# Inverse roots from Sqrt on ScalarE and a reciprocal on VectorE, in a two-block transformer on one core

**Profile.** One profiled execution on the slowest core, in us unless ns is written; L12 is line 12 of the kernel. 1 busy time (PEld: TensorE's weight loads), 2 busy tenths in 40 slices (PEclk: granted clock), 3 DMA queues, 4 the chain that ended last, 5 costly groups with the idle time before them and its releaser, 6 DMA issues.

```text
span 2781.3 us, 42822 instructions
## 1 busy us (share of the span) xinstructions
PE 2565.7 (92%) x17783; PEld 2334.5 (84%) x17783; DVE 1702.6 (61%) x2794; ACT 1414.8 (51%) x2437; POOL 204.0 (7%) x223
## 2 busy tenths in 40 slices
PE   3699999999998999999999989889999899997987
PEld 2689998999986888888888868778889599995587
DVE  6867667777867765676666655544554556653254
ACT  2346556554455554555455466656654465443253
POOL 0011111100001000000000021111100200001101
PEclk7889999999999999999999989999999899997698
DMA  9966666689874876786676523333335245551032
GB/s 317 378 203 206 191 197 202 207 264 301 289 229 144 236 216 192 223 239 182 191 190 191 173 91 126 108 100 98 130 122 167 61 149 170 180 170 61 1 122 76
DMA packets 506592, 493.16 MB, mean 177 GB/s; under 512 B 15063, under 2 KB 480366, under 8 KB 506126
## 3 DMA queue, kind: packets, MB, share of 16 engines
q1 hardware_dynamic: 506398, 490.42, 56.6%
HBM read 488.28 MB, written 2.10 MB: 176 GB/s over the span
## 4 chain that ended last, share of the span: by engine, by line
PE 79%; DVE 7%; ACT 7%; DMA 2%; issue 2%; POOL 1%; SPq 1%; DVEq 0%; ACTq 0%
PE bank L462 17%; PE bank L445 14%; PE bank L447 14%; PE bank L446 14%; PE bank L464 9%; DVE acc L1505 2%; DMA araw<-in_w_ada_dram 2%; PE bank L937 2%; ACT L1009 1%; ACT L1010 1%; ACT wh L986 1%; POOL X L2143 1%; DVE wl L1475 1%; PE bank L850 1%; DVE t L1832 1%
## 5 line engine op out<-in xcount | busy, mean ns | idle before, releaser
L1475 DVE TENSOR_TENSOR wl<-wraw,wh 128x512 fp32r<-128x512 f32 x1464 | 1021.5, 703 | 894.0 <-ACT wh L986 891.5
L986 ACT ACTIVATE wh<-wraw 128x512 fp32r<-128x512 f32 x1464 | 915.8, 630 | 1149.0 <-PE bank L447 749.0
L445 PE MATMUL bank<-ah,wh 128*128 128x272 f32 (+1 forms) x3488 | 1034.8, 297 | 36.5 <-DVE wl L1475 16.7
L447 PE MATMUL bank<-ah,wl 128*128 128x272 f32 (+1 forms) x3488 | 1007.2, 289 | 0.0
L446 PE MATMUL bank<-al,wh 128*128 128x272 f32 (+1 forms) x3488 | 1003.0, 288 | 0.0
L445 PEld LDWEIGHTS bank<-ah,wh 128*128 128x128 f32 x3488 | 668.9, 192 | 59.4 <-issue 26.6
L446 PEld LDWEIGHTS bank<-al,wh 128*128 128x128 f32 x3488 | 668.0, 192 | 4.1 <-issue 1.2
L447 PEld LDWEIGHTS bank<-ah,wl 128*128 128x128 f32 x3488 | 667.7, 191 | 0.0
L462 PE MATMUL bank<-pair,wh 128*128 128x512 f32 x1408 | 495.5, 396 | 8.6 <-DVE pair L1573 5.3
L464 PE MATMUL bank<-pair,wl 128*128 128x256 f32 x1408 | 395.9, 281 | 0.0
L462 PEld LDWEIGHTS bank<-pair,wh 128*128 128x128 f32 x1408 | 265.7, 189 | 70.6 <-DVE pair L1573 9.3
(11 more groups left out here) (317 smaller groups left out, 2246.7 us busy)
## 6 DMA issues: line engine op xcount, KB each, us to landing
araw<-in_w_ada_dram SPq DMA_DIRECT2D x192, 512.0 KB, 5.1
wraw<-in_w_ffn_in_dram SPq DMA_DIRECT2D x176, 512.0 KB, 5.3
wraw<-in_w_in_dram SPq DMA_DIRECT2D x74, 1024.0 KB, 6.2
wraw<-in_attn_w_in_dram SPq DMA_DIRECT2D x48, 1024.0 KB, 5.2
wraw<-in_gla_w_in_dram SPq DMA_DIRECT2D x48, 1024.0 KB, 5.3
wraw<-in_w_ffn_out_dram SPq DMA_DIRECT2D x40, 1024.0 KB, 5.4
wraw<-in_w_out_dram SPq DMA_DIRECT2D x16, 1024.0 KB, 7.6
wraw<-in_attn_w_out_dram SPq DMA_DIRECT2D x16, 1024.0 KB, 5.3
```

The costliest lines, as they stand in the source:

```text
L445: pe.e.matmul(out(j), wh, ah(kt), start=first(j, i), stop=False, skip_group_check=True)
L447: m = pe.e.matmul(out(j), wl, ah(kt), start=False, stop=last(j, i), skip_group_check=True)
L986: act.e.activation(k.wh[:, s % RING, :], src, ACT.Copy).then_inc(k["high_made"], 1)
L1475: dve.e.tensor_tensor(k.wl[:, r, :], src, k.wh[:, r, :].bitcast(F32), ALU.subtract).then_inc(k["low_made"], 1)
```

**Old kernel.**

| what | value |
|---|---|
| time, median of 3 runs (lowest to highest) | 2783.78 us (2778.62 to 2784.27) |
| the profiled execution: its time, its span | 2782.63 us, 2781.3 us |
| PE busy | 2565.7 us, 92% of the span |
| DVE busy | 1702.6 us, 61% |
| ACT busy | 1414.8 us, 51% |
| chain that ended last, by engine | PE 79%, DVE 7%, ACT 7%, DMA 2%, issue 2% |
| PE busy in 1640 to 2000 us, nine windows of 40 us added | 325.3 us of 360 us |
| granted TensorE clock in 1840 to 1880 and 1880 to 1920 us | 0.85, 0.89 |

**Task.**

```python
def rmsnorm(t, gain):
    y = t32 * lax.rsqrt(jnp.mean(t32 * t32, axis=-1, keepdims=True) + EPS)
...
def first_block(...):
    h = rmsnorm(x, g_pre_mix[l]) * (1.0 + scale1) + shift1
    ...                                        # sliding window attention, HGRN2 recurrence
    o_h = rmsnorm(o_h, hg_norm[l])             # per head of 128
    ...
    x = x + gate1 * rmsnorm(y, g_post_mix[l])
    h = rmsnorm(x, g_pre_ffn[l]) * (1.0 + scale2) + shift2
    ...                                        # gated feed-forward
    x = x + gate2 * rmsnorm(y, g_post_ffn[l])

def attention_mixer(h, w_in, q_norm, k_norm, w_out, ang_row, ang_col):
    proj = h @ w_in
    ...
    q = apply_axial_rope(rmsnorm_2(q, q_norm), ang_row, ang_col)   # 16 heads of 128
    k = apply_axial_rope(rmsnorm_2(k, k_norm), ang_row, ang_col)   # 8 heads of 128
    ...                                        # softmax attention
    return (o * jax.nn.silu(gate)) @ w_out

def gla_mixer(...):
    ...                                        # chunked gated linear attention, both directions
    o = rmsnorm_2(o, o_norm)                   # 4 heads of 512
    return (o * jax.nn.silu(g_out[:, pad:])) @ w_out
```

**Change tried.** An inverse root was Ln and then Exp on ScalarE. It becomes one Sqrt on ScalarE and, on VectorE, a reciprocal in place just before the first use. This holds for all 8 residual-stream roots, the 24 head roots of attention, the two roots of the recurrence's output (128x1024 each, whose reciprocal is cut in four of 128x256) and the root of the last mixer (4 tiles of 128x272). The squares and gained copies of the 24 heads move from two slots in the next unit to the end of their own unit, and some softmax steps are laid at other distances.

```diff
@@ -858,7 +858,7 @@
     for g in range(8):
         a = A2 + A2_GAP * g
         steps += [(a, tokens, (g,))] + [(a + x, scores, (g, n)) for n, x in enumerate(SCORES2)]
-        steps += [(a + x, weights, (g, j)) for j, x in enumerate((11, 12, 14))]
+        steps += [(a + 11 + j, weights, (g, j)) for j in range(3)]
         steps += [(a + 15, meta, (g,)), (a + 16, values, (g, 0)), (a + 17, values, (g, 1))]
     for at, do, args in sorted(steps, key=lambda x: x[0]):
         yield s0 + at
@@ -1003,16 +1003,9 @@
     k.act.e.activation(k.sq[:, i % 4, 0:src.shape[-1]], src, ACT.Square).then_inc(k["squares_made"], 1)
 
 
-def act_inverse_root(k, dst, sums, n):
-
-    act = k.act
-    act.after(act.step(act.e.activation(dst, sums, ACT.Ln, bias=k.col[:, 0:1], scale=1.0 / n)))
-    return act.e.activation(dst, dst, ACT.Exp, scale=-0.5)
-
-
 def act_root(k, dst, n):
 
-    act_inverse_root(k, dst[:, 0:n], k.b(6, n), D).then_inc(k["root_made"], 1)
+    k.act.e.activation(dst[:, 0:n], k.b(6, n), ACT.Sqrt, bias=k.col[:, 0:1], scale=1.0 / D).then_inc(k["root_made"], 1)
 
 
 def act_start(k):
@@ -1176,7 +1169,8 @@
     act.e.activation(k.qk[:, 0, :], q, ACT.Square).then_inc(k["oh_squared"], 1)
     yield at + 68
     act.wait_ge(k["oh_summed"], hf + 1)
-    act_inverse_root(k, k.qk[:, 1, :], k.bank[:, 2:4, :].rearrange("p a b -> p (a b)"), P).then_inc(k["oh_root_made"], 1)
+    act.e.activation(k.qk[:, 1, :], k.bank[:, 2:4, :].rearrange("p a b -> p (a b)"), ACT.Sqrt, bias=k.col[:, 0:1],
+                     scale=1.0 / P).then_inc(k["oh_root_made"], 1)
 
 
 def act_mixers(k):
@@ -1293,32 +1287,34 @@
 
 
 def act_attn_in(k):
-    act, u0 = k.act, k.unit["attn_in"]
+    act, u0, tile = k.act, k.unit["attn_in"], k.proj2
     for c, u in enumerate(ATTN_IN_ORDER):
         act_unit(k, u0 + c)
-        if u >= 16:
-            act.wait_ge(k["attn_in_evicted"], c + 1)
-            x = flat(k.proj2[:, 2 * u:2 * u + 2, :])
+        act.wait_ge(k["attn_in_evicted"], c + 1)
+        if u < 12:
+            gain = k.vec[:, 1, 52:53] if u < 8 else k.vec[:, 1, 53:54]
+            for j in range(2):
+                i = ROPED[u] - 2 + j
+                if i >= 4:
+                    act.wait_ge(k["heads_summed"], i - 3)
+                act.e.activation(k.sq[:, i % 4, :], tile[:, 2 * u + j, :], ACT.Square).then_inc(k["heads_squared"], 1)
+                if i >= 4:
+                    act.wait_ge(k["head_crossed"], i - 3)
+                act.e.activation(k.t4[:, i % 4, :], tile[:, 2 * u + j, :], ACT.Copy,
+                                 scale=gain).then_inc(k["heads_gained"], 1)
+        elif u >= 16:
+            x = flat(tile[:, 2 * u:2 * u + 2, :])
             act.e.activation(x, x, ACT.Silu).then_inc(k["gates_made"], 1)
 
 
 def act_attention2(k):
     act, scale, s0 = k.act, P ** -0.5, 8 * k.unit["attn_in"]
-
-    def squares(n, j):
-        e, u = ROPE2[n]
-        i, tile = 2 * n + j, k.proj2[:, 2 * u + j, :]
-        act.wait_ge(k["attn_in_evicted"], e + 1)
-        act.wait_ge(k["heads_summed"], i - 3) if i >= 4 else None
-        act.e.activation(k.sq[:, i % 4, :], tile, ACT.Square).then_inc(k["heads_squared"], 1)
-        act.wait_ge(k["head_crossed"], i - 3) if i >= 4 else None
-        act.e.activation(k.t4[:, i % 4, :], tile, ACT.Copy,
-                         scale=k.vec[:, 1, 52:53] if u < 8 else k.vec[:, 1, 53:54]).then_inc(k["heads_gained"], 1)
 
     def root(i):
         act.wait_ge(k["heads_summed"], i + 1)
         act.wait_ge(k["head_made"], i - 1) if i >= 2 else None
-        act_inverse_root(k, k.rsh[:, i % 2, :], k.b(4), P).then_inc(k["head_root_made"], 1)
+        act.e.activation(k.rsh[:, i % 2, :], k.b(4), ACT.Sqrt, bias=k.col[:, 0:1],
+                         scale=1.0 / P).then_inc(k["head_root_made"], 1)
 
     def tokens(g):
         u = g % 2
@@ -1349,12 +1345,11 @@
 
     steps = []
     for n, (e, u) in enumerate(ROPE2):
-        steps += [(8 * e + 9, squares, (n, 0)), (8 * e + 11, squares, (n, 1))]
         steps += [(8 * e + 17, root, (2 * n,)), (8 * e + 21, root, (2 * n + 1,))]
     for g in range(8):
         a = A2 + A2_GAP * g
         steps += [(a + 1, tokens, (g,))] + [(a + x + 2, exps, (g, n)) for n, x in enumerate(SCORES2)]
-        steps += [(a + 12, weights, (g, 0)), (a + 15, weights, (g, 2)), (a + 16, meta, (g,))]
+        steps += [(a + 12, weights, (g, 0)), (a + 14, weights, (g, 2)), (a + 16, meta, (g,))]
     for at, do, args in sorted(steps, key=lambda x: x[0]):
         yield s0 + at
         do(*args)
@@ -1432,7 +1427,7 @@
         yield
     act.wait_ge(k["head_sums_made"], 4)
     sums = proj[:, 0:8:2, :]
-    act_inverse_root(k, sums, sums, 512).then_inc(k["head_sums_made"], 1)
+    act.e.activation(sums, sums, ACT.Sqrt, bias=k.col[:, 0:1], scale=1.0 / 512).then_inc(k["head_sums_made"], 1)
 
 
 def act_finish(k):
@@ -1519,6 +1514,12 @@
     dve.wait_ge(k["mod_taken"], taken)
     dve.after(dve.step(dve.e.scalar_tensor_tensor(out=dst[:, :], in0=k.mod[:, lo:lo + 16], scalar=plus, in1=g,
                                                   op0=ALU.add, op1=ALU.mult)))
+
+
+def dve_reciprocal(k, ap, sem, value):
+    dve = k.dve
+    dve.wait_ge(sem, value)
+    dve.after(dve.step(dve.e.reciprocal(ap, ap)))
 
 
 def dve_start(k):
@@ -1549,7 +1550,7 @@
         dve_ada(k, step)
     for s in range(RING):
         dve_split(k, s)
-    dve.wait_ge(k["root_made"], 1)
+    dve_reciprocal(k, k.rs[:, 0:S], k["root_made"], 1)
     dve_first_mods(k, 0)
 
 
@@ -1753,8 +1754,12 @@
         m = dve.e.tensor_copy(sc[hi, :, 256 * i + 64:256 * i + 128], cp[hi, :, i, :])
     m.then_inc(k["within_placed"], 1)
     rs = k.qk[:, 1, :]
-    yield at + 71
-    dve.wait_ge(k["oh_root_made"], hf + 1)
+    for h in range(4):
+        yield at + 70 + h
+        dve.wait_ge(k["oh_root_made"], hf + 1)
+        m = dve.step(dve.e.reciprocal(rs[:, h * S:(h + 1) * S], rs[:, h * S:(h + 1) * S]))
+    yield at + 75
+    dve.after(m)
     dve.e.tensor_tensor(q, q, rs, ALU.mult).then_inc(k["oh_normed"], 1)
     yield at + 77
     dve.wait_ge(k["oh_normed"], hf + 1)
@@ -1816,7 +1821,7 @@
 def dve_residual(k, stage, root, y, coef, n, m_n, gain=None):
 
     dve = k.dve
-    dve.wait_ge(k["root_made"], root)
+    dve_reciprocal(k, k.rs[:, 0:n], k["root_made"], root)
 
     def low(kt):
         dve.wait_ge(k["operand_high"], 16 * stage + kt + 1)
@@ -1838,7 +1843,7 @@
             low(kt)
     k.x_base += 16
     if stage is not None:
-        dve.wait_ge(k["root_made"], root + 1)
+        dve_reciprocal(k, k.rs2[:, 0:m_n], k["root_made"], root + 1)
 
 
 def dve_plus(k, dst, b, sem, value):
@@ -1936,10 +1941,12 @@
         i = 2 * n + j
         r, s = k.rt[:, i % 2, :], k.rsh[:, i % 2, :]
         dve.wait_ge(k["head_root_made"], i + 1)
+        rooted = dve.step(dve.e.reciprocal(s, s))
         dve.wait_ge(k["head_sined"], i + 1)
         dve.wait_ge(k["head_cosed"], i + 1)
         dve.e.tensor_tensor(r, r, k.t4[:, i % 4, :], ALU.add).then_inc(k["head_crossed"], 1)
         dve.wait_ge(k["head_crossed"], i + 1)
+        dve.after(rooted)
         dve.e.tensor_tensor(k.proj2[:, 2 * u + j, :], r, s, ALU.mult).then_inc(k["head_made"], 1)
 
     def most(g, n):
@@ -1975,7 +1982,7 @@
         a = A2 + A2_GAP * g
         for n, x in enumerate(SCORES2):
             steps += [(a + x + 1, most, (g, n)), (a + x + 3, recip, (g, n))]
-        steps += [(a + 13, middle, (g,)), (a + 17, taken, (g,))]
+        steps += [(a + 13, middle, (g,)), (a + 18, taken, (g,))]
         if g < 7:
             steps += [(8 * (17 + g) + 3, lambda g: dve_gated(k, g), (g,))]
     for at, do, args in sorted(steps, key=lambda x: x[0]):
@@ -2081,7 +2088,7 @@
 def dve_gla_out(k):
 
     dve, proj = k.dve, k.proj2
-    dve.wait_ge(k["head_sums_made"], 5)
+    dve_reciprocal(k, proj[:, 0:8:2, :], k["head_sums_made"], 5)
     dve.wait_ge(k["outs3_taken"], 16)
 
     def low(kt):
```

**Effect.** Run time went up by 0.93%.

The changed kernel took 2805.15 us (median of 4 runs, 2803.72 to 2811.67) against 2781.2 us for the kernel before (4 runs): a ratio of 1.0093, with a 95% interval of 1.0069 to 1.0117. The forecast was 2773 us, faster.

The account below looks back on a forecast made before the run. TensorE was taken to bound the kernel. The terms 13 + 5 + 3 - 4 - 5 - 1 gave 11 us off, so 2773 us, with a range of 2757 to 2790 us.

Parts of the forecast that it names:

- A head's root leaves its bank 1.7 us earlier, 13 us off: Second block's input projection: only Sqrt reads the bank, so TensorE's 14.5 us of waits for head roots shrink by 13 us.
- About 14 new table loads at the exponentials, and still 5 us off there: Second block's input projection: Exp no longer finds its table loaded, so only 5 of the exponentials' 14.0 us go.
- The earlier copy of the turned weights and a steadier clock give 3 us: Second block's input projection: copying turned weights earlier and a steadier clock together take 3 us more off.
- 24 reciprocals add 50 us to VectorE, 4 us of it on the path: Beside the projection: head reciprocals, 2.0 us each, load a half-idle VectorE ahead of maxima and weight slices; 4 us added.
- 5 us more before the last output projection: Last mixer's root, where all waits: reciprocal of 1088 columns takes about 7.7 us, less 1.28 and 1.11 saved; 5 us added.
- The recurrence's two roots: nothing either way: Recurrence's output: each root saves ScalarE 2.3 us and loads VectorE with 7.5 us; no change in time.
- The strongest way to be slower: Reciprocals hold TensorE over 1 us per head, 2 to 3 per recurrence root; about 2795 us; chance of slower 0.18.
- 17 us off in this stage: Second block's input projection: 13 off at roots, 5 at exponentials, 3 from weights and clock, less 4 for VectorE's reciprocals.
- 6 us on outside it: Outside that projection: 5 us more before the last output projection, 1 us more for four residuals and the first norm.

**Why the prediction was wrong.**

The prediction was faster by 11 us; the change made the kernel slower by 24 us. **The main cause is the move of the heads' squares to the end of their unit, which the prediction left out altogether.** With only this move undone the changed kernel took 2781.8 us instead of 2805.2; with only this move done to the kernel before it took 2800.2 us instead of 2783.8. That is the step of the prediction that failed: its sum has no term for the moved squares, so it puts them at nothing, without a reason, and the runs show 16 to 25 us. Beside it the changed places of the softmax steps, forecast as part of 3 us off, cost 8 to 9.5 us.

The stage that the move hits is the second block's input projection, where the norms of 24 heads and the softmax lie beside the weight products. ScalarE must round a weight slice every 2.4 us there (16 units of 8 slices in 306.9 us) to keep TensorE's ring of four filled, and now it also stops at each unit's end until VectorE has evicted the unit. Its waits for that in front of the squares grew from 1.8 to 37.9 us, and TensorE paid for them at exponentials, copied weights and roots.

The profiled executions say where the cost of the move arises. "Distances" are the changed places of the softmax steps.

| kernel | time (us) | input projection | low-rank gates |
|---|---|---|---|
| before (three timings) | 2781.2 to 2783.8 | 306.9 | 29.5 |
| squares moved, nothing else | 2800.2 | 318.2 | 33.8 |
| Sqrt and reciprocal, nothing else | 2772.3 | 285.2 | 33.9 |
| Sqrt, reciprocal, squares moved | 2796.9 | 311.1 | 33.3 |
| Sqrt, reciprocal, distances | 2781.8 | 292.7 | 33.2 |
| all of it: the changed kernel | 2805.2 | 317.8 | 33.8 |

In that stage the move costs 11.3 us with Ln and Exp and 25 to 26 us with Sqrt and reciprocal. So under half of it is the stop itself; the larger part comes in only with the new roots, whose reciprocals (1.85 us each) stand ahead of the eviction in VectorE's queue. With these reciprocals over one column, in a kernel that leaves the rest of the roots as they are, the stage took 298.6 us instead of 317.8. (The whole kernel's 16.4 us for the move alone hold 4.3 us of the low-rank gates, which the kernel with Sqrt and reciprocal alone shows too.) When the squares of both heads were put two slices later, still together, the kernel took 2786.2 us: it is mostly the wait and not the work.

Point by point:

- *A head's root leaves its bank 1.7 us earlier, 13 us off*: right. The waits for a root fell from 14.5 us to 2.9 us, and to nothing with the squares and distances back.
- *About 14 new table loads at the exponentials, and still 5 us off there*: the loads were 16 against 3 before, but the waits did not fall. They rose to 21.6 us, and with Sqrt and reciprocal as the only change they were 18.2 us, against 14.0 us before.
- *The earlier copy of the turned weights and a steadier clock give 3 us*: wrong in sign for the distances, the second step that failed. They cost: 8.2 us came back when they alone were undone, and 9.5 us more when they were undone after the squares (2781.8 to 2772.3 us). The wait that is theirs is 8.4 us at the next group's transposes: the prediction didn't count that taking the outputs had moved one slice later, right in front of them. The clock was right in sign for the roots alone: that kernel's products in this stage were busy 9.3 us less, at a granted clock of 0.98 in place of 0.96. In the changed kernel it was 0.95.
- *24 reciprocals add 50 us to VectorE, 4 us of it on the path*: the size was close (24 x 1.845 = 44 us), and on their own they cost less than Sqrt gave back: with Sqrt and reciprocal as the only change this stage took 285.2 us instead of 306.9. But they are not independent of the squares: over one column in place of 272 they took 19.1 us off the changed kernel.
- *5 us more before the last output projection*: right, 4.5 us. ScalarE's and VectorE's timelines of the changed kernel there:

```profile
2655.99 1.28 ACT L1430 ACT_TABLE_LOAD   x1
2657.28 1.20 ACT L1430 ACTIVATE proj<-proj,cs 128x1088 f32<-128x1088 f32 x1
```

```profile
2658.52 6.95 DVE L1522 RECIPROCAL proj<-proj 128x1088 f32<-128x1088 f32 x1 [6.00 <-ACT proj L1430]
2665.51 1.33 DVE L2102 SCALAR_TENSOR_TENSOR t<-proj,vec 128x272 f32<-128x272 f32 x3
```

  From the table load to the first normed tile it is 9.5 us; before it was 2645.20 - 2640.25 = 4.95 us.
- *The recurrence's two roots: nothing either way*: small but not nothing. That stage took 193.3 us before and 196.3 to 197.8 us in all kernels with reciprocals, 193.2 us in the other one without. At the first root VectorE was busy for the whole of 432 to 438 us and TensorE for 4.5 of these 6 us (6.0 before).
- *The strongest way to be slower* (about 2795 us: VectorE's reciprocals hold TensorE by way of the maxima and weight slices behind them) named the right queue but not the step in it that costs most: the eviction for which ScalarE had been made to stop.

The sum of the parts, from the timed runs: Sqrt and reciprocal alone -10.7 us (2772.3 against 2783.0), squares +24.6 (2796.9 against 2772.3), distances +8.2 (2805.2 against 2796.9), together +22. The -10.7 is close to the forecast -11, and that is luck: the forecast had 17 us off in this stage and 6 us on outside it, and the profiled execution has 21.7 us off in it, but at the recurrence, the last root and the low-rank gates 13 us on.

One stage is explained in part. The low-rank gates took 29.5 us before and 33.8 us after with the same work; the windows view of just this stage, before and then changed, shows that TensorE was busy all but 0.6 us in both, at a granted clock of 0.88 and 0.76:

```profile
2202.80:2232.30 29.50, 28.92 (x127) 19.26 (x127) 8.47 (x18) 3.82 (x6) 0.00 (x0) 0.88 0.00 1
```

```profile
2214.20:2248.00 33.80, 33.22 (x126) 22.38 (x126) 10.59 (x19) 1.65 (x3) 0.00 (x0) 0.76 0.00 1
```

So the 4.3 us are the clock and no wait. Three more kernels show the same two lengths with the same two clocks: 33.8 us and 0.76 with only the squares moved, 33.9 us and 0.76 with only Sqrt and reciprocal, 29.5 us and 0.88 in the changed kernel with both heads' squares two slices later. So neither part of the change decides it; why the clock stays low longer in some kernels stays open.

**What to carry to other kernels.**

Work that waits for another engine's late step must not stand at the head of an in-order queue that also feeds the bottleneck. Ask of each moved instruction not what it costs but what it makes the queue behind it wait for, and what stands ahead of that in the other engine's queue. A change in several parts should be timed in its parts: here a gain of 11 us was buried under two other changes that cost 33 us.

**What the runs showed of the hardware.**

- VectorE's reciprocal costs 6.3 ns a column of float32 where a product of two 128x272 tiles takes about 0.44 us in all: 1.85 us against 0.44. The Trainium skill, page "VectorE: DVE Perf Modes", section "First, the fixed hardware budget", says that the reciprocal is an iterative divide with a repeat count of 8. By that rule our estimate is several times a plain operation, and the trace agrees.
- Every Ln followed by an Exp loaded a table twice (35 and 35 loads of 1.283 us before; the line of the Ln is below), and the instruction behind a load started at once (2655.99 to 2657.28 us). The Trainium skill, page "ScalarE: Activation LUTs", section "Table sets: the hidden batching unit", says that ln and then exp take one load, because one set has both. Here the trace disagrees, and the measurement decides: each pair had two. With Sqrt all 35 roots together have 35 loads fewer (79 in the whole program against 114), though not one by one: at the heads it is 29 against 51.

```profile
L1009 ACT ACT_TABLE_LOAD x35 | 44.9, 1283 | 0.6
```

- Removing waits was worth more than the waits: in the stage of the head norms, with only the roots changed, 12.4 us less idle time came with 9.3 us less busy time for the same 1839 products. The granted clock was 0.98 against 0.96, by estimate 5 to 6 of the 9.3 us.
